# Row lists of the first three experts by rank products and masks, and the lists of all experts made behind their gathers

### What does this kernel compute?

```python
def _moe(u, router_w, router_bias, w_gate, w_up, w_down, sh_gate, sh_up, sh_down):
    B, T, D = u.shape
    xf = u.reshape(B * T, D)
    idx, w = _route(xf, router_w, router_bias)
    routed = _routed_experts(xf, idx, w, w_gate, w_up, w_down)
    return (routed.astype(u.dtype) + _swiglu(xf, sh_gate, sh_up, sh_down)).reshape(B, T, D)
# in the trunk, around it, where alpha = DEEPNORM_ALPHA:
    x = _layer_norm(alpha * x + (1 + g_a) * out, ln_g[l, 0], ln_b[l, 0])
    u = x * (1 + sc_m) + sh_m
    y = _moe(u, ...)
    x = _layer_norm(alpha * x + (1 + g_m) * y, ln_g[l, 1], ln_b[l, 1])
```

### What was edited?

The lists of the first three experts are made on their own. TensorE counts, for each token, the chosen tokens up to it (`upto`, `ones`); VectorE masks this rank with the choice and compares it with the slot numbers; TensorE multiplies the masks with a column of token numbers, which leaves a token number in each slot; VectorE makes indices of it. The three gathers wait for these. The lists of all experts follow in `moe_front` as before, but are turned and made to indices after the first rows were turned, and `norm_rest` goes behind the first expert on VectorE.

```diff
             def experts(l):                                  # GpSimd
                 base = l * NE
-                wait(pool, "index_ready", l + 1)
...
-                pool.wait_ge(sem("xi_ready"), base + 3)
                 for e in range(3):
+                    pool.wait_ge(sem("xi_ready"), base + e + 1)
                     gather(e, sem(f"xg_full{e}"))
...
+            def pick_first(l):                               # VectorE
+                wait(dve, "rank_full", l + 1)
+                rank = rank3.rearrange("p (t e) -> p t e", t=3)
+                full = psum[3][:, 256:256 + 3 * FIRST].rearrange("p (t e) -> p t e", t=3)
+                run.do(tt(rank[:, 0:2, :], full[:, 0:2, :], sel[:, 0:2, 0:FIRST], ALU.mult))
+                run.do(tt(rank[0:64, 2, :], full[0:64, 2, :], sel[0:64, 2, 0:FIRST], ALU.mult))
+                run.settle()
+                for e in range(FIRST):
+                    for r, tiles, n in ((P, slice(0, 2), 2), (64, slice(2, 3), 1)):
+                        ins = tt(hot[0:r, e, tiles, :], rank[0:r, tiles, e:e + 1].to_broadcast([r, n, CAP]),
+                                 slot_no[0:r, :].unsqueeze(1).to_broadcast([r, n, CAP]), ALU.is_equal)
+                        if n == 2:
+                            run.run(ins)
+                    ins.then_inc(signal("hot_ready"), 1)
+                for e in range(FIRST):
+                    wait(dve, "ids_full", FIRST * l + e + 1)
+                    run.run(dve.tensor_copy(xi[:, e:e + 1], psum[e][:, 288:289]))
+                    ts(xi[:, e:e + 1], xi[:, e:e + 1], -2.0, half_late[:, 0:1], ALU.mult, ALU.add)\
+                        .then_inc(sem("xi_ready"), 1)
...
             def moe_front(l):                                # VectorE
                 dve.wait_ge(sem("router_loaded"), 16 * (2 + 3 * l))
                 choose(l)
+                pick_first(l)
                 add_ada(FRONT_ADA[l])
                 normed_tile(2 * l, 0)
                 wait(dve, "order_full", l + 1)
                 run.run(tt(wanted, pair0[:, :], psum[7][0:NE, NE:NE + TOK], ALU.subtract))
                 run.run(tt(wanted, wanted, selT, ALU.mult))
                 list_rows(run, listed, tab2).then_inc(signal("tab2_ready"), 1)
-                job = ("places", l)
-                turn.wait_full(dve, job)
-                index_rows(run, slice(0, NE), psum[turn.bank(job)][:, 0:NE])
-                dve.nop().then_inc(turn.is_free(job), 1)
-                dve.nop().then_inc(signal("index_ready"), 1)
...
-                for e in range(3):                           # VectorE, experts
-                    rows_wanted(e, e)
-                norm_rest(l)
                 rows_turned(0, 0)
+                wait(dve, "placed", l + 1)
+                index_rows(run, slice(0, NE), psum[7][:, 448:448 + NE])
...
                 for e in range(3):
                     one(e, e, first=(e == 0))
+                    if e == 0:
+                        norm_rest(l)
...
                 wait(pe, "chosen", l + 1)                    # TensorE, moe_front
                 for t, (t0, r) in enumerate(TILES):
+                    for past in range(t + 1):
+                        ins = mm(psum[3][0:r, 256 + FIRST * t:256 + FIRST * (t + 1)],
+                                 (upto if past == t else ones)[0:tile_rows(past), 0:r], sel[0:tile_rows(past), past, 0:FIRST],
+                                 start=(past == 0), stop=(past == t))
+                ins.then_inc(signal("rank_full"), 1)
+                for t, (t0, r) in enumerate(TILES):
                     ins = pe.transpose(psum[6][0:NE, t0:t0 + r], sel[0:r, t, :], ident[0:r, 0:r])
                 ins.then_inc(signal("selT_full"), 1)
+                for e in range(FIRST):
+                    wait(pe, "hot_ready", FIRST * l + e + 1)
+                    for t in range(3):
+                        r = tile_rows(t)
+                        for half in range(2):
+                            ins = mm(psum[e][64 * half:64 * half + 64, 288:289], hot[0:r, e, t, :],
+                                     token_back[0:r, t:t + 1], start=(t == 0), stop=(t == 2),
+                                     skip_group_check=True)
+                    ins.then_inc(signal("ids_full"), 1)
...
-                wait(pe, "tab2_ready", l + 1)
-                job = ("places", l)
-                turn.wait_free(pe, job)
-                pe.transpose(psum[turn.bank(job)][:, 0:NE], tab2.rearrange("e h r -> e (h r)"), ident[0:NE, 0:NE])\
-                    .then_inc(turn.is_full(job), 1)
...
-                wait(pe, "index_ready", l + 1)               # TensorE, experts
                 late.wait_freed(pe, FRONT_ADA[l])
                 rows(0, 0, 0, fresh=True)
+                wait(pe, "tab2_ready", l + 1)
+                pe.transpose(psum[7][:, 448:448 + NE], tab2.rearrange("e h r -> e (h r)"), ident[0:NE, 0:NE])\
+                    .then_inc(signal("placed"), 1)
                 for e in range(3):
                     one(e, e, 0, fresh=(e < 2))
```

More of the change, by code:

```diff
@@ L60 @@
 OVER_UNIT = SLOT_UNIT[1]
+FIRST = 3
+FAR = 512
 MOD_CHUNK = {("shift_a", 0): 0, ("scale_a", 0): 2, ("gate_a", 0): 4, ("shift_m", 0): 6, ("scale_m", 0): 8,
@@ L259, in hybrid_trunk_step @@
         tri8 = sb("tri8", [P, 8, 8])
+        slot_no = sb("slot_no", [P, CAP])
+        token_back = sb("token_back", [P, 3])
+        half_late = sb("half_late", [P, 1])
         pair0 = sb("pair0", [NE, TOK])
@@ L352, in hybrid_trunk_step @@
         small = flat_s[:, 6 * 3 * NE:6 * 3 * NE + 128]
+        rank3 = small[:, 80:80 + 3 * FIRST]
         listed = flat_s[0:NE, 1280:1280 + CAP]
         selT = flat_s[0:NE, 1408:1408 + TOK]
+        hot = flat_h[:, 0:3 * FIRST * CAP].rearrange("p (e t n) -> p e t n", t=3, e=FIRST)
         eq3 = flat_h[:, 0:3 * TOPK * NE].rearrange("p (t k e) -> p t k e", t=3, k=TOPK)
@@ L430, in sample_ada @@
             return int(1 <= b <= ADA_IN_SAMPLE - 2)
-        moe_pe = ["router_full", "selT_full", "order_full"] + ["sh_gu_full", "sh_turned", "sh_down_full"] * 3 + ["over_turned"]
+        moe_pe = ["router_full", "rank_full", "selT_full", "ids_full", "ids_full", "ids_full", "order_full", "placed"] + ["sh_gu_full", "sh_turned", "sh_down_full"] * 3 + ["over_turned"]
         moe_act = ["sigmoid_ready", "selT_ready"] + ["sh_silu", "sh_hT_ready", "sh_out"] * 3
-        moe_dve = ["chosen", "ada_added", "tab2_ready", "index_ready", "over_ready", "weighed"]
+        moe_dve = ["chosen"] + ["hot_ready"] * 3 + ["ada_added", "tab2_ready", "over_ready", "weighed"]
         moe_dve += ["sh_hidden"] * 3 + ["diag_ready", "over_listed", "over_placed"]
@@ L496, in hybrid_trunk_step @@
             turn_jobs += [(s, t, half) for t in range(3) for half in range(2)]
-            if s in ("moe0", "moe1"):
-                turn_jobs += [("places", int(s[-1]))]
         turn = BankRing(sem, "turn", [3, 4], turn_jobs)
@@ L853, in _ @@
             run.do(pool.iota(nth[:, :].bitcast(I32), pattern=[[1, TOPK]], base=1, channel_multiplier=0))
+            run.do(pool.iota(slot_no[:, :].bitcast(I32), pattern=[[1, CAP]], base=1, channel_multiplier=0))
+            run.do(pool.iota(token_back[:, :].bitcast(I32), pattern=[[-P, 3]], base=FAR, channel_multiplier=-1))
             run.run(pool.memset(half_id[:, :], 0.0))
             triangle(half_id[:, :], ALU.is_ge, 63, [[0, 1]], -1, 1.0)
+            run.run(pool.memset(half_late[:, :], 2.0 * FAR))
+            triangle(half_late[:, :], ALU.is_ge, 63, [[0, 1]], -1, 2.0 * FAR + 1)
             run.do(pool.iota(ov_code[:, :].bitcast(I32), pattern=[[-1, (BLOCKS - 1) * NE]], base=1000 - NE,
@@ L860, in _ @@
             run.do(pool.tensor_copy(nth[:, :], nth[:, :].bitcast(I32)))
+            run.do(pool.tensor_copy(slot_no[:, :], slot_no[:, :].bitcast(I32)))
+            run.do(pool.tensor_copy(token_back[:, :], token_back[:, :].bitcast(I32)))
             run.do(pool.tensor_copy(ov_code[:, :], ov_code[:, :].bitcast(I32)))
```

### What does the profiler show before the change?

How to read it: one execution, slowest core, us unless ns; L and a number is a source line. 1 busy time by engine, 2 the same in 40 slices (tenths; PEclk the granted TensorE clock), 3 DMA queues, 4 the chain that set the end, 5 groups by cost and what they waited for, 6 DMA issues and landing times. The chain is left out here.

```text
span 1990.5 us, 32240 instructions
## 1 busy us (share of the span) xinstructions
PE 1616.0 (81%) x12465; PEld 991.1 (50%) x12466; DVE 628.5 (32%) x1718; ACT 278.8 (14%) x609; POOL 335.1 (17%) x411
## 2 busy tenths in 40 slices
PE   6997999587767998777799877787787899887775
PEld 4455665354444554444466655554444555544442
DVE  1212146511403332221421244447212233321225
ACT  0221221011001111010012122211011111110110
POOL 3000100122212222221000100000222222222220
PEclk9998999699988999999889888887899999999998
DMA  9478884699997999998835299995899999999965
GB/s 345 176 275 327 309 322 159 238 422 424 423 364 306 395 421 422 411 422 328 366 138 190 87 376 373 369 344 233 326 424 423 408 421 402 421 419 405 410 280 242
DMA packets 113861, 674.03 MB, mean 339 GB/s; under 512 B 26679, under 2 KB 39095, under 8 KB 73300
## 3 DMA queue, kind: packets, MB, share of 16 engines
q1 hardware_dynamic: 66736, 571.24, 71.3%
q10 hardware_dynamic: 21236, 54.92, 7.7%
q0 software_dynamic: 25776, 46.27, 6.4%
HBM read 651.03 MB, written 46.94 MB: 351 GB/s over the span
## 5 line engine op out<-in xcount | busy, mean ns | idle before, releaser
L2456 PE MATMUL bank<-ring,work 128*64 128x256 f32 x4128 | 482.7, 386 | 93.7 <-DMA ring<-in_exp_w 90.3
L2456 PEld LDWEIGHTS bank<-ring,work 128*64 128x64 f32 x4128 | 328.0, 139 | 284.4 <-issue 100.2
L2468 PE MATMUL bank<-ring,work 128*64 128x512 f32 x1032 | 254.5, 611 | 62.5 <-DVE work L1874 60.3
L887 POOL DMA_INDIRECT work<-u_d,work x128 | 131.2, 1025 | 784.5 <-DVE work L1842 460.6
L1842 DVE COPY work<-work 128x1 int32<-128x1 int32 (+1 forms) x128 | 19.3, 153 | 662.0 <-ACT work L1282 661.2
L2182 PE MATMUL bank<-ring,uT 128*128 128x512 f32 (+1 forms) x768 | 220.6, 504 | 2.7 <-DMA ring<-in_fox_w_o 1.5
L2182 PEld LDWEIGHTS bank<-ring,uT 128*128 128x128 f32 (+1 forms) x768 | 105.8, 169 | 111.8 <-issue 99.3
L894 POOL DMA_INDIRECT pair_d<-work x128 | 132.8, 1038 | 114.4 <-issue 68.2
L2468 PEld LDWEIGHTS bank<-ring,work 128*64 128x64 f32 x1032 | 74.4, 137 | 151.8 <-issue 148.6
L1276 ACT COPY work<-bank 128x512 f32<-128x512 f32 x128 | 75.1, 587 | 398.5 <-PE bank L2468 369.5
L2448 PE MATMUL bank<-ident,work 128*128 128x128 f32 x516 | 97.1, 311 | 12.1 <-DMA work<-u_d,work 12.1
(11 more groups left out here) (372 smaller groups left out, 1533.6 us busy)
## 6 DMA issues: line engine op xcount, KB each, us to landing
ring<-in_exp_w SPq DMA_DIRECT2D x128, 2048.0 KB, 21.0
ring<-in_exp_w SPq DMA_DIRECT2D x128, 1024.0 KB, 20.4
ring<-in_ada_w SPq DMA_DIRECT2D x24, 2048.0 KB, 11.9
ring<-in_cache_k SPq DMA_DIRECT2D x64, 512.0 KB, 13.1
ring<-in_cache_v SPq DMA_DIRECT2D x64, 512.0 KB, 14.5
ring<-in_gla_w_in SPq DMA_DIRECT2D x6, 2048.0 KB, 17.4
ring<-pair_d ACTq DMA_DIRECT2D x6, 2048.0 KB, 21.5
ring<-in_kv_w_mod SPq DMA_DIRECT2D x4, 2048.0 KB, 10.6
```

The costliest lines, as they stand in the source:

```text
L887: pool.indirect_dma_start(out=xg[:, s, :], out_offset=None, in_=u_d, in_offset=bass.IndirectOffsetOnAxis(ap=xi[:, s:s + 1], axis=0), bound ...
L2456: ins = mm(psum[s][64 * c:64 * c + 64, 0:2 * P].rearrange("p (a n) -> p a n", a=2), xT[:, s, j * P + 64 * half:j * P + 64 * half + 64], gu ...
L2468: ins = mm(psum[3 + s][64 * c:64 * c + 64, :], hT[:, s, 64 * f:64 * f + 64], w[:, f, c * 512:(c + 1) * 512], start=(f == 0), stop=(f == 1) ...
```

### How long did it take before?

| | before |
|---|---|
| time, median of 3 runs (us) | 1990.12 (1986.69 to 1994.07) |
| profiled execution: time / span (us) | 1992.13 / 1990.5 |
| mean granted TensorE clock | 0.932 |
| busy TensorE / VectorE / ScalarE / GpSimd (us) | 1616.0 / 628.5 / 278.8 / 335.1 |
| chain that ended last: DMA of expert weights | 16% |
| chain that ended last: TensorE, expert gate and up (L2456) | 6% |
| TensorE idle before gate and up, until expert weights landed (us) | 90.3 |

### What was predicted before the run?

The prediction took the expert stage to be bound by the weight DMA at 421 GB/s. A refill delay of 5.4 us plus 2.5 for moved bytes minus 1.5 for fewer gaps gave 6.4 us a layer, 13 over two: 2003 us, range 1993 to 2009.

### Faster or slower?

Change in run time: +0.62%.

The changed kernel takes 2004.36 us (median of 11 runs) where the kernel before takes 1991.96 us (11 runs beside them): a ratio of 1.0062, with a 95% interval of 1.0048 to 1.0076, so about 12.4 us slower. The profiled execution took 2009.6 us (span 2008.0), the longest of the eleven.

What follows compares the result with a forecast made beforehand.

Steps and rivals of the forecast that it cites:

- the earlier gather would bring little: VectorE, first row copy: comes at about 375.6 instead of 377.3, only 1.7 us earlier, since the full lists stay ahead.
- the refills would wait behind the shared down load: Sync engine's queue: the first refill goes out at 390 instead of 384.61, when the moved normalising ends, 5.4 us late.
- the 1.05 MB of shared down weights: Weight DMA stream: these bytes, which used idle DMA, join the stream and cost 2.5 us a layer at 421 GB/s.
- about 1.5 us a stage comes back: Weight DMA stream: a stream with a backlog has fewer gaps, which gives back about 1.5 us a layer.
- the delay reaches the end: TensorE waits for weights before the shared products start, so 6.4 us a layer reaches the end, 13 us over two.
- The strongest way to the other side: Shared products: the stream recovers its delay there, leaving only the 1.7 us a layer earlier start, 1986.7 us; no own chance.

### Why was the prediction right, and where it was off?

The main cause: the first refills of the weight ring (the three slots that hold expert weights) leave late. The sync engine waits for the normalising of tiles 1 and 2 before it loads the shared down weights, and every refill stands behind that load in its program. Now that the normalising is done behind expert 0, that wait ends last: the first refill of the two expert stages leaves 33.4 and 33.9 us after the choice (the end of VectorE's picking of the experts), before it was 28.7 and 27.6. With only that one load moved behind three experts' refills, the changed kernel takes 1991.94 us, 1.0002 of the time before, against 2004.36 us as it stands: 12.4 us, 6.2 us a stage. The forecast was 2003 us (1993 to 2009), from 6.4 us a stage.

- That the earlier gather would bring little, as the full lists still stand ahead of the first row copy on VectorE: right. The first gather leaves 11 us earlier after the choice, and the rows then lie turned for 5.5 us until VectorE comes to them. The size was off: 1.7 us a stage was forecast for the copy, 2.4 and 2.6 were measured. The picking took 6.2 us (6 had been estimated), but the stretch behind it, from the modulation add to the lists' end, shrank from 13.7 to 13.0 us, as VectorE no longer waits 0.6 us there for TensorE's count. The forecast had taken that stretch over unchanged, which is the step that was off.
- That the refills would wait behind the shared down load until the moved normalising ends: right, and shown from both sides. The normalising moved alone, in the kernel before, makes it 2007.89 us (1.0086), with the first refill 35.9 and 36.0 us after the choice; and with the load out of the way the changed kernel, moved normalising and all, is as fast as the kernel before (1.0002, interval 0.9985 to 1.0019). The delay was forecast as 5.4 us; it is 4.7 in the first stage and 6.3 in the second.
- That the 1.05 MB of shared down weights, which used DMA engines with room, would cost 2.5 us a stage in a busy stream: borne out within the 95% interval. The kernel before with that load alone moved behind three refills took 1995.83 us, 4.7 us more, 2.35 a stage, where the interval allows 1.0 to 4.0.
- That about 1.5 us a stage comes back as a late stream has fewer gaps: no run shows this term, and the forecast named no rows for it. What the runs show is a remainder of that size: the first refills of the changed kernel leave 7.0 and 8.3 us later than with the load moved away, and the time differs by 6.2 us a stage, some 1.4 us less than the mean of the two. Taken together, the intervals of the two times are wider than that, and why it would come back stays open. That the forecast came so close to the measured time is therefore in part luck.
- That the delay reaches the end, since TensorE waits for weights before the shared products start: right. These waits, from 385 to 560 us in the first stage, went from 15.8 to 23.5 us. The strongest way to the other side, a recovery beside the shared products, did not come: expert 20, the last ahead of the shared products, is 6.2 and 7.5 us late in the two stages, the last expert 6.6 and 7.6.

The profiled execution of the changed kernel came to its first choice 5.4 us later than that of the kernel before (361.3 against 355.9). This is not the longer constants: the changed kernel with the moved load has the same front and came there at 355.8. The three kernels with the old front came there between 352.4 and 355.9, so single executions differ by such amounts; why is not shown.

How such a wait looks is worth knowing: in the timeline the load's own row is 0.39 us long, and only the 34.5 us since the issue before it hint at a wait. The waits of the sync engine's queue name it: 33.8 us for the normalising's last pass, where it was 22.0. The Trainium skill, page "Perfetto Trace Analysis", section "DMA Instruction — HWDGE (DVE, Sync)", puts the reported start of such an issue at the moment when all its semaphores are satisfied; the trace agrees, with a start at 393.88 right at the normalising's end (392.57 + 1.28 = 393.85).

### What carries over to other kernels?

When work is moved later on an engine, look up who waits for its end on other engines, and above all what stands behind that wait in an in-order queue of loads: here a load that left at 393.88 us and that TensorE asks for ahead of the shared products, which start at 558.83, 165 us later, held up the refills of a ring that is short of weights. An engine's free time is no measure of what a move costs, and neither is an earlier start upstream as long as the same engine's program has the old work in between. The place of a load counts as well: moved from a stretch in which the DMA engines had room into the busy stream, the same 1.05 MB cost 4.7 us over two stages.

### What did the runs show of the hardware?

The weight stream runs at the same rate in all five kernels once it has a backlog, 421 to 426 GB/s in every 30 us stretch from 420 to 540 us; what differs between them is when it starts and which bytes it holds. The Trainium skill, page "DMA: Bandwidth & Descriptors", section "Where 436 GB/s comes from", states a ceiling of 435 GB/s at the ports and says that reads from device memory are bound near 358 instead, half of a stack's 716; on this one core the measurement differs from the second figure and lies close under the first.

The same load of 1.05 MB lands 5.0 us after its issue in the changed kernel, where the DMA engines had just been idle, 6.3 us in the kernel before, and 14.8 and 14.1 us when it is issued behind three experts' refills, in the changed kernel and in the kernel before (medians of two loads each).
